# Expert layer: two leftover slots scattered as four partial rows, list matmuls in column groups, gather ahead of the scatter waits

### What does this kernel compute?

```python
def expert_choice_moe(h, router_w, w_gate, w_up, w_down):
    C = EC_CAPACITY_FACTOR * L // N_EXPERTS          # L = 4112, 16 experts: C = 514 tokens
    aff = jax.nn.softmax(logits, axis=-1)
    gate, idx = lax.top_k(jnp.swapaxes(aff, 1, 2), C)
    xg = jax.vmap(lambda hb, ib: hb[ib])(h, idx)
    hid = jax.nn.silu(jnp.einsum('becd,edf->becf', xg, w_gate)) * jnp.einsum('becd,edf->becf', xg, w_up)
    y = jnp.einsum('becf,efd->becd', hid, w_down) * gate[..., None].astype(h.dtype)
    return jax.vmap(lambda yb, ib: jnp.zeros((L, D), yb.dtype).at[ib.reshape(-1)].add(yb.reshape(-1, D)))(y, idx)
```

### What does the change do?

For the experts 0 to 14 the two matmuls with ones, ScalarE's scaling and the one scatter of two rows go. VectorE scales the four partial sums as it copies them out of their bank, and GpSimd adds the four pairs of rows to `acc` with four indirect DMAs, each issued after the one before it has landed, since they add to the same rows. They no longer wait for the four scatters of 128 rows. The wait until all scatters have landed, which frees the index buffer, moves behind the gathers of e+1, and the index and gate tiles have three buffers instead of two. The list matmuls swap their operands and run in four column groups of 32, whose four results a constant matrix adds. The last expert keeps the old way with the two rows.

```diff
@@ pe_list, pe_sel
                 for j in range(NT):
-                    t = pe.matmul(o[0][0:85, 0:32], lhsT=ohV[:, j, :, :].rearrange("p v a -> p (v a)"), rhs=ohB[:, j, :],
-                                  start=j == 0, stop=j == NT - 1)
+                    g4 = 32 * (j % 4)
+                    t = pe.matmul(o[0][g4:g4 + 32, 0:85], lhsT=ohB[:, j, :], rhs=ohV[:, j, :, :].rearrange("p v a -> p (v a)"),
+                                  start=j < 4, stop=j >= NT - 4, skip_group_check=True)
...
-                    t = pe.matmul(o[1][32 * q:32 * q + 32, 0:25], lhsT=cv[0:85, :], rhs=K["sel"][0:85, q, :], start=True, stop=True)
+                    t = pe.matmul(o[1][32 * q:32 * q + 32, 0:25], lhsT=K["sumb"][:], rhs=cv[:, :, q:20:4], start=True, stop=True)
@@ pe_moe
-                        if pi == 0 and e >= 1:
-                            pe.wait_ge(S("ev_dve"), 4 * e)
-                            pe.wait_ge(S("ev_act"), 4 * e)
-                            pe_rem(pe, e - 1)
                         if nxt and pi == 2:
                             if e >= 1:
-                                pe.wait_ge(S("yr"), e)
+                                pe.wait_ge(S("ev_dve"), 4 * e)
                             pe_list(pe, e + 1)
...
-                    if e >= 1:
-                        pe.wait_ge(S("yr"), e)
@@ dve_idx
-                par = e % 2
+                par = e % 3
                 v.wait_ge(S("sel"), e + 1)
-                if e >= 2:
-                    v.wait_ge(S("scatd"), e - 1)
+                if e >= 3:
+                    v.wait_ge(S("scatd"), e - 2)
@@ dve_evac
+                v.wait_ge(S("gat"), e + 1)
                 if half == 0 and e >= 1:
-                    v.wait_ge(S("remT"), e)
-                v.tensor_copy(out=remt[:, 512 * half:512 * half + 512], in_=R[:, :]).then_inc(S("rm"), 1)
+                    v.wait_ge(S("yscr"), 64 * e)
+                v.tensor_scalar(out=remt[:, 512 * half:512 * half + 512], in0=R[:, :], scalar1=gat[e % 3][:, 4:5], scalar2=None,
+                                op0=ALU.mult).then_inc(S("rm"), 1)
@@ act_moe, act_cv
-                        if pi == 1 and e >= 1:
-                            act_yr(act, e - 1)
...
-                act.activation(out=cv[0:85, :], in_=o[0][0:85, 0:32], func=AF.Copy).then_inc(S("cv"), 1)
+                lists = o[0][:, 0:85].rearrange("p (v a) -> p v a", v=5)
+                act.activation(out=cv[:, :, 0:17], in_=lists, func=AF.Copy)
+                act.activation(out=cv[:, :, 17:20], in_=lists[:, :, 16:17].to_broadcast([128, 5, 3]), func=AF.Copy).then_inc(S("cv"), 1)
@@ pool_moe
                     if e >= 1:
-
                         pool_rem(p, e - 1)
-                        p.wait_ge(S("yscr"), 16 * e)
-                        p.sem_inc(S("scatd"), 1)
                     if e + 1 < NE:
                         pool_gather(p, e + 1)
-                    else:
+                    if e >= 1:
+                        p.wait_ge(S("yscr"), 64 * e)
+                        for st in range(4):
+                            p.wait_ge(S(f"ysc{st}"), 16 * e)
+                        p.sem_inc(S("scatd"), 1)
+                    if e == LAST:
@@ pool_rem
-                p.wait_ge(S("yr"), e + 1)
-                for st in range(4):
-                    p.wait_ge(S(f"ysc{st}"), 16 * (e + 1))
-                p.indirect_dma_start(out=acc, out_offset=bass.IndirectOffsetOnAxis(ap=idxi[e % 2][0:2, 4:5], axis=0),
-                                     in_=yr[0:2, :], in_offset=None, compute_op=ALU.add).then_inc(S("yscr"), 16)
+                p.wait_ge(S("rm"), 2 * e + 2)
+                for q in range(4):
+                    if q >= 1:
+                        p.wait_ge(S("yscr"), 64 * e + 16 * q)
+                    p.indirect_dma_start(out=acc, out_offset=bass.IndirectOffsetOnAxis(ap=idxi[e % 3][0:2, 4:5], axis=0),
+                                         in_=remt[32 * q:32 * q + 2, :], in_offset=None, compute_op=ALU.add).then_inc(S("yscr"), 16)
```

More of the change, by code:

```diff
@@ L192, in build @@
              ("eblk", [128, 128], F32), ("eltri", [128, 128], F32),
-             ("sel", [128, 4, 25], BF16), ("iota32", [128, 32], BF16), ("rown", [128, 16], I32),
+             ("sumb", [128, 32], BF16), ("iota32", [128, 32], BF16), ("rown", [128, 16], I32),
              ("toka", [128, NT], F32), ("tokb", [128, NT], F32), ("rsum", [128, 2], F32), ("obase", [128, 1], F32),
@@ L932, in build @@
             ohV = sb("ohV", [128, NT, 5, 17], BF16, s2)
-            cv = sb("cv", [128, 32], BF16, s2)
+            cv = sb("cv", [128, 5, 20], BF16, s2)
             idxv = sb("idxv", [128, 25], F32, s2)
             idxf = sb("idxf", [128, 5], F32, s2)
-            idxi = [sb(f"idxi{i}", [128, 5], I32, s2) for i in range(2)]
-            gat = [sb(f"gat{i}", [128, 5], F32, s2) for i in range(2)]
+            idxi = [sb(f"idxi{i}", [128, 5], I32, s2) for i in range(3)]
+            gat = [sb(f"gat{i}", [128, 5], F32, s2) for i in range(3)]
             xg = sb("xg", [128, 5, D], BF16, s2)
@@ L1063, in pe_xgT, with pe_rem @@
                 t.then_inc(S("xgtr"), 1)
[L1065 to L1073, removed]
+            def pe_rem(pe):
+                o = grp(LAST)[1]
+                pe.wait_ge(S("rm"), 2 * LAST + 2)
+                pe.wait_ge(S("ev_last"), 2)
                 for k in range(2):
@@ L1148, in pe_moe @@
                         if unit == 41 and not nxt:
-                            pe_rem(pe, e)
+                            pe_rem(pe)
             def pe_remacc(pe, e, half, R):
@@ L1312, in dve_last @@
                 dve_remt(v, e, 1)
-                v.wait_ge(S("yr"), NE)
+                v.wait_ge(S("yr"), 1)
                 v.wait_ge(S("og4"), 16)
@@ L1327, in dve_add @@
                     v.wait_ge(S(f"og{st}"), 16)
-                    t = v.scalar_tensor_tensor(out=yt[st][:, half * 512:half * 512 + 512], in0=M[st][:, :], scalar=gat[e % 2][:, st:st + 1],
+                    t = v.scalar_tensor_tensor(out=yt[st][:, half * 512:half * 512 + 512], in0=M[st][:, :], scalar=gat[e % 3][:, st:st + 1],
                                                in1=yt[st][:, half * 512:half * 512 + 512], op0=ALU.mult, op1=ALU.add)
@@ L1334, in dve_remt @@
                 v.wait_ge(S("remh"), 2 * e + half + 1)
-                if half == 0 and e >= 1:
-                    v.wait_ge(S("remT"), e)
+                if half == 0:
+                    v.wait_ge(S("yscr"), 64 * e)
                 v.tensor_copy(out=remt[:, 512 * half:512 * half + 512], in_=R[:, :]).then_inc(S("rm"), 1)
@@ L1341, in dve_evac @@
                 v.wait_ge(S("remh"), 2 * e + half + 1)
+                v.wait_ge(S("gat"), e + 1)
                 if half == 0 and e >= 1:
-                    v.wait_ge(S("remT"), e)
-                v.tensor_copy(out=remt[:, 512 * half:512 * half + 512], in_=R[:, :]).then_inc(S("rm"), 1)
+                    v.wait_ge(S("yscr"), 64 * e)
+                v.tensor_scalar(out=remt[:, 512 * half:512 * half + 512], in0=R[:, :], scalar1=gat[e % 3][:, 4:5], scalar2=None,
+                                op0=ALU.mult).then_inc(S("rm"), 1)
                 for st in range(2):
                     v.wait_ge(S("down"), 2 * e + half + 1)
-                    if st == 0 and e == 0 and half == 0:
-                        v.wait_ge(S("gat"), 1)
                     if half == 0 and e >= 1:
                         v.wait_ge(S(f"ysc{st}"), 16 * e)
-                    v.tensor_scalar(out=yt[st][:, half * 512:half * 512 + 512], in0=M[st][:, :], scalar1=gat[e % 2][:, st:st + 1],
+                    v.tensor_scalar(out=yt[st][:, half * 512:half * 512 + 512], in0=M[st][:, :], scalar1=gat[e % 3][:, st:st + 1],
                                     scalar2=None, op0=ALU.mult).then_inc(S("ev_dve"), 1)
@@ L1438, in act_cv @@
                     act.wait_ge(S("sel"), e)
-                act.activation(out=cv[0:85, :], in_=o[0][0:85, 0:32], func=AF.Copy).then_inc(S("cv"), 1)
+                lists = o[0][:, 0:85].rearrange("p (v a) -> p v a", v=5)
+                act.activation(out=cv[:, :, 0:17], in_=lists, func=AF.Copy)
+                act.activation(out=cv[:, :, 17:20], in_=lists[:, :, 16:17].to_broadcast([128, 5, 3]), func=AF.Copy).then_inc(S("cv"), 1)
             def act_yr(act, e):
[L1443 to L1446, removed]
+                o = grp(e)[1]
+                act.wait_ge(S("remT"), 1)
                 for k in range(2):
-                    t = act.activation(out=yr[0:2, k * 512:(k + 1) * 512], in_=o[k][0:2, :], func=AF.Copy, scale=gat[e % 2][0:2, 4:5])
+                    t = act.activation(out=yr[0:2, k * 512:(k + 1) * 512], in_=o[k][0:2, :], func=AF.Copy, scale=gat[e % 3][0:2, 4:5])
                 t.then_inc(S("yr"), 1)
@@ L1457, in act_evac @@
                     act.activation(out=yt[st][:, half * 512:half * 512 + 512], in_=M[st][:, :], func=AF.Copy,
-                                   scale=gat[e % 2][:, st:st + 1]).then_inc(S("ev_act"), 1)
```

(22 more changed lines are left out.)

### Where does the old version spend its time?

The page is one execution under the profiler, slowest core; times in us unless marked ns, Lnnn a source line. Parts: engine busy times, 40 slices in busy tenths (PEclk is TensorE's granted clock), DMA queues, the critical chain, the costliest instruction groups (busy, mean ns, idle before and its releaser), DMA issues.

```text
span 3536.5 us, 76179 instructions; the slowest of 8 cores (3524.0 to 3536.5 us)
## 1 busy us (share of the span) xinstructions
PE 3219.8 (91%) x28077; PEld 2179.1 (62%) x28077; DVE 1606.0 (45%) x3306; ACT 1601.4 (45%) x2238; POOL 353.2 (10%) x397
## 2 busy tenths in 40 slices
PE   3888799999999995599999999999999999999996
PEld 1444455656555553468668667767766866776773
DVE  2342555565655554434434434444443443444434
ACT  3433677777777763234233333333333433333325
POOL 0000000000000001001101100100100110010012
PEclk9999899999999986699999999999999999999998
DMA  5231211111111114489889899989999988999996
GB/s 176 84 94 50 88 54 57 54 57 54 57 54 57 51 51 160 148 316 282 283 294 311 289 292 325 284 284 325 287 281 322 293 287 300 309 284 295 324 291 241
DMA packets 145527, 719.65 MB, mean 203 GB/s; under 512 B 21620, under 2 KB 39412, under 8 KB 76560
## 3 DMA queue, kind: packets, MB, share of 16 engines
q1 hardware_dynamic: 126896, 654.62, 53.6%
q0 software_dynamic: 18272, 60.16, 8.0%
HBM read 639.60 MB, written 75.99 MB: 202 GB/s over the span
## 4 chain that ended last, share of the span: by engine, by line
PE 37%; DMA 17%; issue 3%; DVE 2%; POOL 1%; ACT 0%; DVEq 0%; POOLq 0%; ACTq 0%; SPq 0%
PE ps_m L1107 17%; PE ps_m L1145 17%; DMA acc<-sb_yt,sb_idxi 8%; DMA sb_xg<-n2d,sb_idxi 4%; DMA acc<-sb_yr,sb_idxi 3%; DMA sb_stg<-wexp 2%; POOL acc L1487 1%; PE ps_m L1163 1%; PE ps_m L1062 1%; DVE sb_hidT L1187 1%; PE ps_m L1024 0%; DVE sb_yt L1351 0%; DMA sb_stg<-acc,sb_rown 0%; DMA out<-sb_stg 0%; DVE sb_thr L1192 0%
## 5 line engine op out<-in xcount | busy, mean ns | idle before, releaser
L1107 PE MATMUL ps_m<-sb_xgT,sb_ring 128*128 128x257 bf16 x11264 | 1277.8, 274 | 10.1 <-DVE sb_hidT L1273 8.9
L1107 PEld LDWEIGHTS ps_m<-sb_xgT,sb_ring 128*128 128x128 bf16 x11264 | 1089.4, 97 | 182.7 <-issue 27.3
L705 ACT ACTIVATE sb_PT<-ps_sc 128x1024 bf16<-128x1024 f32 (+2 forms) x658 | 607.4, 957 | 143.6 <-PE ps_sc L608 141.4
L1145 PE MATMUL ps_m<-sb_ring,sb_hidT 128*128 128x512 bf16 x2816 | 616.6, 379 | 0.0
L1381 ACT ACTIVATE sb_sg<-ps_m 128x257 f32<-128x257 f32 x704 | 268.8, 385 | 724.6 <-PE ps_m L1107 700.4
L1273 DVE TENSOR_TENSOR sb_hidT<-sb_sg,ps_m 128x257 bf16<-128x257 f32 x704 | 293.9, 423 | 651.4 <-ACT sb_sg L1381 637.5
L1005 DVE CAST sb_ring<-sb_stg 128x2048 bf16<-128x2048 f32 x344 | 423.3, 1240 | 189.3 <-DMA sb_stg<-wexp 183.3
L1145 PEld LDWEIGHTS ps_m<-sb_ring,sb_hidT 128*128 128x128 bf16 x2816 | 272.9, 98 | 336.4 <-issue 15.6
L1003 ACT ACTIVATE sb_ring<-sb_stg 128x2048 bf16<-128x2048 f32 x184 | 350.8, 1908 | 233.5 <-DMA sb_stg<-wexp 218.7
L608 PE MATMUL ps_sc<-sb_qt,sb_KT 64*128 64x256 bf16 (+1 forms) x2952 | 295.0, 276 | 26.6 <-ACT sb_PT L705 10.9
L625 PE MATMUL ps_ab<-sb_VL,sb_PT 128*128 128x129 bf16 (+1 forms) x2882 | 239.9, 224 | 26.2 <-ACT sb_PT L705 14.4
(11 more groups left out here) (197 smaller groups left out, 2416.6 us busy)
## 6 DMA issues: line engine op xcount, KB each, us to landing
sb_stg<-wexp SPq DMA_DIRECT2D x528, 1024.0 KB
sb_xt<-hx SPq DMA_DIRECT2D x33, 512.0 KB, 4.0
sb_stgB<-hx SPq DMA_DIRECT2D x32, 512.0 KB, 3.9
acc<-sb_stgB SPq DMA_DIRECT2D x32, 512.0 KB, 2.9
n2d<-sb_n2b SPq DMA_DIRECT2D x32, 256.0 KB, 2.0
out<-sb_stg SPq DMA_DIRECT2D x16, 512.0 KB, 7.3
ptd<-sb_pTs SPq DMA_DIRECT2D x33, 128.0 KB, 1.9
sb_ptl<-ptd SPq DMA_DIRECT2D x33, 128.0 KB, 3.8
```

Of the source, the lines that this page charges most:

```text
L705: act.activation(out=PT[s % NPT][:, :, 0:w], in_=src[:, :, 0:w], func=AF.Exp, **kw).then_inc(S("exp"), 1)
L1107: t = pe.matmul(pair(e, ui)[k][:, 0:257], lhsT=w[:, cc, fl * 128:(fl + 1) * 128], rhs=xgT[e % 2][:, cc, half * 257:half * 257 + 257], star ...
L1145: t = pe.matmul(M[st][:, :], lhsT=hidT[:, f, st * 128:(st + 1) * 128], rhs=w[:, unit % 4, :], start=f == 0, stop=f == NF - 1)
```

### What were the times without the change?

| | |
|---|---|
| time, median of 3 runs | 3551.49 us (3551.08 to 3553.8) |
| profiled execution, span of the slowest core | 3536.5 us (cores 3524.0 to 3536.5) |
| TensorE busy | 3219.8 us, 91% of the span |
| VectorE, ScalarE busy | 1606.0 us, 1601.4 us, 45% each |
| GpSimd busy | 353.2 us, 10% |
| DMA, mean over the span | 203 GB/s |

### Did it help?

New time over old: 1.0446, so slower.

| | before | after |
|---|---|---|
| time, median of 4 runs each | 3551.28 us (3548.84 to 3553.8) | 3711.21 us (3708.2 to 3715.77) |
| ratio, 95% interval | | 1.0446 (1.0422 to 1.047) |
| span of the profiled execution, slowest core | 3536.5 us | 3711.6 us (own time 3713.16 us) |
| TensorE busy | 3219.8 us | 3225.4 us |
| GpSimd busy | 353.2 us | 405.0 us |

What follows compares the result with a forecast made beforehand. The prediction took a chain of scatters, gather and transposes, not TensorE's work, as the bound. To 3551 us it added about 145, from 129 for the later gather and 14 to 28 for the clock: 3695 us, range 3630 to 3745.

Steps and rivals of the forecast that it cites:

- The bound: At fourteen expert boundaries: TensorE waits for the next rows' gather, 28.7 us in all; scatters, gather and transposes close the loop.
- TensorE's relief: Per expert, 1.88 us of matmuls leave TensorE, beside the chain, so it only arrives earlier at the same wait.
- The first small scatter lands only with the big ones ahead of it: In GpSimd's queue: it enters right behind the big scatters and lands with them, near 2137 us.
- The second starts where the old one did: On the chain: the second small scatter is issued where the old two-row one was, with no delay counted.
- From the second one's issue to the gather's: Two landings of 7.5 us, turnarounds of some 0.8 us, one issue of 1.64 us with 0.3 us: 18.5 us.
- TensorE will stand some 13 us at the transposes of step 6: At each boundary, ahead of the transposes that follow the gather: TensorE idles some 13 us.
- The clock: Behind each stop part of TensorE's work may run at 1.2 GHz: 1 to 2 us each, 14 to 28 us.
- The tail: The end of the kernel has room, so no time was added for it.
- The sum: Whole kernel: 3551 us plus about 145 us, predicted as 3695 us.
- The other side: First small scatter does not queue, lands in 8 us; gather about 3 us earlier, 3515 us; chance of over 0.2% faster 0.11.

### Why was the prediction right, and what in it was not?

The change made the kernel slower, 3711.21 us against 3551.28 (ratio 1.0446), because it put four small scatters in series ahead of the next expert's gather, for which TensorE waits. The prediction said 3695 us in a range of 3630 to 3745 for this reason. That the series is the cause is shown by two runs: with nothing changed but the gather issued ahead of the four scatters the kernel took 0.9964 of the time before (0.9931 to 0.9998), and with three of the four left out 0.9979 (0.9941 to 1.0016).

- The bound: a chain of scatters, gather and transposes closes the loop, not TensorE's work. It held for the change: TensorE waited for the gather 28.7 us before and 117.4 us after at the 14 boundaries from one expert to the next, and its busy time was 3220 and 3225 us. Before, the chain was only just ahead of the weight stream. The 28.7 us are the slowest core's; on four of the others TensorE waited less for the gather (6.5 to 14.7 us) than for VectorE's product, which waits for weights (14.8 to 23.4 us). After the change the gather's wait was the longer one on all eight cores.
- TensorE's relief is worth nothing: it held, and for one reason more than was given. In the changed kernel the 1.88 us of sums and some 1.0 us of lists per expert only bring TensorE to its wait earlier. With the gather issued ahead of the small scatters that wait is gone, and TensorE's relief still brought nothing. This kernel took 0.9964 of the time before. The kernel before with its old sums and lists, and only its gather issued ahead of the wait for the two-row scatter's landing, took 0.9952 (0.9923 to 0.9982), measured beside the same runs. What holds TensorE there is the weight stream, slowed by the big scatters: in the profile before, its queue moved 5.04 MB in the 30 us around them, 168 GB/s, and 2.86 MB in the 9 us behind, 318 GB/s. ScalarE's and VectorE's casts wait for it, and TensorE waited 49.6 us behind them, where it had waited 3.6 us before the change.
- The first small scatter lands only with the big ones ahead of it: it held. It landed about 23 us after its issue behind the big ones. Issued ahead of them it landed within 5.3 us at the two boundaries that show it, and the kernel with that order took 1.0116 of the time before (1.0066 to 1.0167), some 100 to 117 us less than the change. The Trainium skill's page "DMA: Bandwidth & Descriptors" (section "Two DMAs through the same engine are not ordered") says that descriptors of one queue on one engine start in order; the trace agrees, with the small scatter about 0.9 us behind the last big one. The same page of the Trainium skill (section "Why a DMA increments its semaphore by 16 and not by 1") adds that for a DMA issued from GpSimd all 16 engines report, whatever its shape. The 32 packets in GpSimd's queue in the stretch of the profile before that held one two-row scatter fit this, but do not show which engines reported.
- The second starts where the old one did: this step failed. It was issued 32.23 us after the first big scatter, the old one 29.07 us after it, a mean of 3.16 us later at each boundary, 44 us in all, which the prediction had at zero. Some 2.3 us of it is the last big scatter itself, which landed 30.5 us after the first one's issue instead of 28.2; some 0.9 us is the small one behind it. Why the big one landed later was not tried.
- From the second one's issue to the gather's: 18.5 us forecast, 18.72 us measured, against 9.64 us before. It held: 127 us of 14 boundaries, 129 forecast.
- TensorE will stand some 13 us at the transposes of step 6: the total is near, the place was not. It stood 8.4 us there in the mean (117.4 in 14) and 5.7 us ahead of it behind the weights (79.9 in 14). This shifts no time, as the stop for the weights only shortens the one for the gather.
- The clock: 1 to 2 us per stop were forecast. The granted clock fell to a mean of 0.77 in the ten microseconds behind a stop of 8.09 us, and the work there took 2.0 us more. But 1.2 us came back, since the first transposes began 8.48 us after the gather's issue instead of 9.71 (means of the 14). From the gather's issue to the next expert's first scatter the period grew by 0.6 us.
- The tail: it had room, as said. From the last expert's first big scatter, that of expert 14, to the end were 157.7 us before and 158.6 us after.
- The sum: 145 us forecast, 160 us timed and 175 us between the profiled spans. On the profiled core it is 44 us for the later start, 127 for the series and 8 for the clock, less 5 at the two ends. The mis-sized term is the start of the second scatter. That the total came so close is in part luck: the 44 us had been put at nothing, the clock's term of about 16 us came to 8, and the timed loss was 15 us smaller than the profiled one.
- The other side, 3515 us if the first small scatter did not queue: it did queue, for 23 us. And with the gather waiting for its indices alone the kernel came to 0.9964 of the time before, 3538 us, so that 3515 had left the weight stream out: the gather was issued 38.33 us after the first big scatter, 0.4 us earlier than before and not 3.

### What carries over to other kernels?

An indirect scatter that must land before the next one costs its landing time (8 to 9 us here), not its bytes. Count how many stand in series ahead of the first transfer that the matmul engine waits for; if it does not touch what they write, issue that transfer first, and only then the ones that nobody waits for. And before you take work off an engine, look at which chain ends last at the boundary: here 2.9 us per expert less on TensorE brought nothing that could be measured, neither with the scatter chain in its way nor, when that was gone, with the weight stream.

### What did the runs show of the hardware?

A scatter of two rows had a landing time of 5.3 us or less ahead of four scatters of 512 KB (two boundaries), about 23 us behind them, 7 to 9 us with only the weight stream beside it and 11 to 14 us behind the five transfers of a gather. In the profile before, GpSimd's queue in the 9 us around one such scatter (2137 to 2146 us; packets, MB, share of the 16 engines):

```profile
q0 software_dynamic: 32, 0.01, 0.6%
```

That is 0.6% of the engines' time for a landing of 7.5 us, while the weight stream's queue had 97.4%. The list matmuls in four column groups of 32 took 0.52 us for 33 of 85 columns, where one group took 1.50 us for 33 of 32 columns. The Trainium skill's page "TensorE: Matmul & The Clock Gate" (section "Why this matters for your kernels") says that matmuls whose outputs lie at different multiples of 32 partitions run concurrently; the trace agrees, with 2.9 times less time for more columns. The operands were swapped in the same step, so the groups' own share is not told apart.
